# Interleaving projection tiles with memory tiles in the preparation of a delta rule

## The chip, the core and the metric

The kernel runs on one core of a Trainium2 chip. The metric is device time in microseconds of one execution. A profiled execution shows each engine: PE (matmuls) with PEld (its weight loads), DVE (elementwise), ACT (activations and casts), POOL and SP, the last two here mostly issuing DMAs.

## The reference

One layer of a streaming encoder for 1024 prompt tokens and 8 x 16 sample tokens (T = 1152 columns). Only this part matters here:

```python
lru_x, lru_y, swa_p, rw, gl = jnp.split(xn @ w_in[l], IN_SPLITS, axis=-1)
q, k, v = jnp.split(swa_p, ...)                       # sliding-window attention, a later stage
k, v = jnp.split(rmsnorm(mem, g) @ w_mem_kv, 2, -1)   # memory K and V, 256 columns, a later stage
...                                                   # rw: the delta rule
a = jax.nn.sigmoid((a0 + al @ a2))                    # from the low-rank inputs wl, al, gl
kk = kk / jnp.maximum(jnp.sqrt(jnp.sum(kk * kk, axis=-1, keepdims=True)), 1e-12)
bonus = jnp.sum(rf * kh * r_k, axis=-1, keepdims=True) * vh
```

## The kernel before

The program is a row of stages. The stage of this change, `stage_prepare`, does two things on the same engines.

**The projection.** All tiles of input weights (128 output features x 1024) stand in one list of the class `Units`. A tile is loaded raw (512 KB, `load`, on SP), cast to a high part (`split_hi`, L163, on ACT), and the rest is made the low part (`split_lo`, L167, on DVE). Raw, high and low parts have two buffers each, by the tile's number modulo 2. A unit is a tile times one block of columns: 24 matmuls in two halves of 12, hi·x_hi and hi·x_lo for eight k first, then lo·x_hi for eight k. The first half waits for the high part alone, the fifth matmul of the second half for the low part. A projection tile (`x`) has three units of 384 columns, a memory tile (`mem`) one unit of 256. Two PSUM banks alternate between units; DVE empties a unit (`empty`, L1114 or L1110) into one of two staging tiles, and SP stores it to HBM. I call the six projection tiles of the stage q0 to q5, and the memory tiles m0 to m5; m6 and m7 are multiplied at the stage's end and emptied in the next stage. In before q0 to q5 come first, at slots 0 to 35 of the stage, and m0 to m5 at slots 36 to 47, two slots each.

**The bodies.** Twelve bodies x = 0 to 11 (three column blocks of four features) prepare the delta rule. Work is put into slots: body x has its slot at 10 + 3x. There PE turns v, and DVE does `sums` (scan) and `keys`, ending in `rk` (L1072); a slot later ACT does `decays` (three exponentials); two slots later PE does `spread` and the bonus sum (which needs `rk`), and DVE does `mixed` (seven operations); four slots later PE turns k and b. The low-rank products (`rate_loras`, `gate_and_norm`) run two bodies and more ahead. When the fourth norm of a column block is summed, ACT takes roots, DVE inverts them, and the next block's low-rank inputs are loaded (`load_loras`, L889, on SP) and activated in place (`lora_inputs`, tanh and sigmoid, on ACT); the next `rate_loras` on PE waits for them. In before that is in slots 10 and 11 for the second block, 22 and 23 for the third.

**Order.** Each engine runs its queue in order. In a slot PE does the projection half first and then the small products; ACT does the high cast last; DVE empties first and makes the low part last; SP loads weights first. `hi_at` puts the high cast at `min(last[j-2]+2, first[j]-2)`, `lo_at` one slot later, and `load_at` loads tile j+2 in the slot of tile j's low part. That load waits for this low part, since both use one raw buffer:

```python
def load(self, eng, j):
    if j >= 2:
        eng.wait_ge(self.rest, j - 1)
    eng.dma_start(self.raw[j % 2][:], self.tiles[j][0]).then_inc(self.arrived[j % 2], 16)
```

Everything that stands behind this load in SP's queue waits too.

Of the kernel before, what the change touches and what calls it, by code (L numbers as in the profile page):

```python
# [30 lines left out]
KM = MIX // P  # L31
# [766 lines left out]
def stage_prepare(nc, env, io):  # L798
# [10 lines left out]
    with Stage(nc, "prepare") as st:  # L809
# [11 lines left out]
        z_tiles = {j: Z_Q + i for i, j in enumerate(j for j in range(len(dense.tiles)) if START <= dense.first[j] < END and dense.tiles[j][1] == "x")}  # L821
        units = {s + 1: u for s, (u, second) in dense.half_at.items() if second and START <= s < END}
# [49 lines left out]
        with nc.Block() as block:  # L872
            @block.sync
            def _(sp):
# [21 lines left out]
                for h in SLOTS:  # L896
                    if h in dense.load_at:
                        dense.load(sp, dense.load_at[h])
                    if h - 1 in units:
                        u = units[h - 1]  # L900
                        j, col, n = dense.units[u]
                        sp.wait_ge(dense.used, u + 1)
                        if u < first_mem:
                            sp.dma_start(io["z"][z_tiles[j], :, col:col + n], staging[ring_of[u] % 2][:]).then_inc(S(f"z_stored{ring_of[u] % 2}"), 16)
                        else:
                            i = u - first_mem
                            sp.dma_start(io["o_mem"][:, i], kv[i % 2]).then_inc(S(f"kv_stored{i % 2}"), 16)
                            sp.dma_start(io["kv"][:, i], kv[i % 2]).then_inc(S(f"kv_stored{i % 2}"), 16)
                    for x in at(LORA_AT, h - 2):
                        if feat(x) == KM - 1 and x < UNITS - 1:  # L910
                            load_loras(chunk_of(x) + 1)
# [3 lines left out]
                for s in range(2):  # L915
                    sp.wait_ge(S(f"z_stored{s}"), 16 * (z_units // 2))
                    sp.wait_ge(S(f"kv_stored{s}"), 32 * (len(mem_units) // 2))
# [46 lines left out]
            def _(act):  # L964
# [50 lines left out]
                for h in SLOTS:  # L1015
# [15 lines left out]
                    if h in dense.hi_at:  # L1031
                        dense.split_hi(act, dense.hi_at[h])

            @block.vector
            def _(dve):
# [64 lines left out]
                def empty(u):  # L1100
                    _, col, n = dense.units[u]
# [2417 lines left out]
```

## Time and profile before

| | |
|---|---|
| median of 3 runs | 2646.37 us (2640.04 to 2649.09) |
| the profiled execution's own time | 2645.22 us |
| its span | 2643.4 us |
| busy: PE, PEld, DVE, ACT, POOL | 94%, 89%, 58%, 38%, 11% |
| mean granted TensorE clock | 0.976 |
| `stage_prepare`, from SP's first load to the next stage's | 342.31 to 528.98 us |

The busy shares are means over stages of different kinds. The stage's first four projection halves (q0, two units) run at the end of the stage ahead, from 332 us. Slot 6 begins at 350.69 us, slot 14 at 386.12, slot 36 at 473.09. A matmul's duration in the trace contains its pipeline; what PE needs for a piece of work is read from the distance between starts. Rows of time give start, duration, engine, line, operation, output and inputs, count, and in brackets the idle time before and what ended it.

### The profile page before, as it was taken

The numbers are of one execution on the slowest core, as the hardware profiler recorded it, in microseconds if no ns is written. First come the engines' busy times: TensorE is split into PE (matmuls) and PEld (weight loads), VectorE is DVE, ScalarE is ACT, GpSimd is POOL, SyncE is SP. The second block draws the span as 40 slices with busy tenths as digits, with TensorE's granted clock in tenths as the row PEclk, the third lists the DMA queues.
The fourth block names the chain that finished last, engine by engine and source line by source line (L and its number), as shares of the span: only waits on it lengthen the run. The fifth ranks groups of instructions, "written<-read, shape, count | busy, mean of one in ns | idle before, by whom it ended". The sixth has DMA issues, their size and how long they took to land. (4 is left out here: it accounts for less than half of the span.)

```text
span 2643.4 us, 49282 instructions
## 1 busy us (share of the span) xinstructions
PE 2497.8 (94%) x20438; PEld 2349.2 (89%) x20438; DVE 1534.2 (58%) x2371; ACT 1002.1 (38%) x1657; POOL 303.9 (11%) x582
## 2 busy tenths in 40 slices
PE   8999989767999999997999998899999999999997
PEld 6999967656998899986999997799998999999997
DVE  5656547655445555455573555388736886468863
ACT  5233157443233333333133322355434554345542
POOL 0111213300000000000002100111112111123310
PEclk9999999888999999998999999899999999999999
DMA  4222357665233223217674455434444334443343
GB/s 153 75 68 67 110 171 244 232 176 153 91 97 97 90 79 105 85 57 245 192 222 136 157 183 183 137 120 128 131 141 161 127 128 137 143 158 127 128 126 96
DMA packets 214446, 360.40 MB, mean 136 GB/s; under 512 B 46080, under 2 KB 150784, under 8 KB 213440
## 3 DMA queue, kind: packets, MB, share of 16 engines
q1 hardware_dynamic: 201840, 332.87, 39.6%
q0 software_dynamic: 6144, 21.24, 2.1%
q10 hardware_dynamic: 6240, 3.15, 0.4%
q8 instruction: 162, 2.65, 0.4%
q14 instruction: 60, 0.49, 0.1%
HBM read 279.44 MB, written 78.66 MB: 135 GB/s over the span
## 5 line engine op out<-in xcount | busy, mean ns | idle before, releaser
L2162 ACT CAST ffn_shared_w_hi<-ffn_shared_w_raw 128x1024 fp32r<-128x1024 f32 (+2 forms) x284 | 283.3, 998 | 576.6 <-PE ffn_bank L2185 396.3
L2169 DVE TENSOR_TENSOR ffn_shared_w_lo<-ffn_shared_w_raw,ffn_shared_w_hi 128x1024 fp32r<-128x1024 f32 (+2 forms) x284 | 328.0, 1156 | 201.0 <-ACT ffn_shared_w_hi L2162 200.4
L2185 PE MATMUL ffn_bank<-ffn_shared_x_hi,ffn_shared_w_hi 128*128 128x384 f32 x1248 | 424.0, 340 | 15.0 <-PEq L111 5.6
L2185 PE MATMUL ffn_bank<-ffn_shared_x_lo,ffn_shared_w_hi 128*128 128x384 f32 x1248 | 421.1, 337 | 0.0
L2185 PE MATMUL mix_bank<-mix_operand,ffn_shared_w_hi 128*128 128x384 f32 x1344 | 270.5, 338 | 19.2 <-DVE mix_operand L2595 19.1
L2185 PEld LDWEIGHTS mix_bank<-mix_operand,ffn_shared_w_hi 128*128 128x128 f32 x1344 | 237.5, 189 | 22.8 <-DVE ffn_shared_w_lo L2169 13.5
L2185 PEld LDWEIGHTS ffn_bank<-ffn_shared_x_hi,ffn_shared_w_hi 128*128 128x128 f32 x1248 | 237.5, 190 | 18.5 <-issue 11.9
L2185 PE MATMUL ffn_bank<-ffn_shared_x_hi,ffn_shared_w_lo 128*128 128x384 f32 x1248 | 247.7, 335 | 0.0
L2185 PEld LDWEIGHTS ffn_bank<-ffn_shared_x_lo,ffn_shared_w_hi 128*128 128x128 f32 x1248 | 237.5, 190 | 0.8 <-issue 0.3
L194 PE MATMUL delta_dense<-x_hi,win_win_hi 128*128 128x384 f32 x576 | 213.2, 370 | 12.7 <-PEq L111 9.7
L2185 PEld LDWEIGHTS ffn_bank<-ffn_shared_x_hi,ffn_shared_w_lo 128*128 128x128 f32 x1248 | 220.0, 188 | 0.0
L194 PE MATMUL delta_dense<-x_lo,win_win_hi 128*128 128x384 f32 x576 | 196.5, 341 | 0.0
L194 PE MATMUL inproj_dense<-x_hi,win_win_hi 128*128 128x384 f32 x528 | 181.7, 344 | 9.3 <-DVE x_lo L605 9.3
L194 PE MATMUL inproj_dense<-x_lo,win_win_hi 128*128 128x384 f32 x528 | 179.1, 339 | 0.0
L2185 PE MATMUL ffn_bank<-ffn_h_hi,ffn_shared_w_hi 128*128 128x384 f32 x528 | 176.4, 334 | 0.0
L2185 PE MATMUL ffn_bank<-ffn_h_lo,ffn_shared_w_hi 128*128 128x384 f32 x528 | 176.4, 334 | 0.0
L2185 PE MATMUL mix_bank<-mix_operand,ffn_shared_w_lo 128*128 128x384 f32 x672 | 148.4, 336 | 0.0
L194 PEld LDWEIGHTS delta_dense<-x_hi,win_win_hi 128*128 128x128 f32 x576 | 109.8, 191 | 24.6 <-issue 17.3
L163 ACT CAST win_win_hi<-win_win_raw 128x1024 fp32r<-128x1024 f32 x68 | 71.0, 1044 | 134.5 <-PE inproj_dense L194 127.1
L2185 PEld LDWEIGHTS mix_bank<-mix_operand,ffn_shared_w_lo 128*128 128x128 f32 x672 | 120.2, 189 | 0.2 <-DVE ffn_shared_w_lo L2169 0.2
L194 PE MATMUL delta_dense<-x_hi,win_win_lo 128*128 128x384 f32 x576 | 112.9, 338 | 0.0
L2185 PE MATMUL ffn_bank<-ffn_h_hi,ffn_shared_w_lo 128*128 128x384 f32 x528 | 112.2, 334 | 0.0
(366 smaller groups left out, 4583.8 us busy)
## 6 DMA issues: line engine op xcount, KB each, us to landing
ffn_shared_w_raw<-in_w_up SPq DMA_DIRECT2D x132, 512.0 KB, 3.5
win_win_raw<-in_w_in SPq DMA_DIRECT2D x52, 512.0 KB, 3.9
ffn_shared_w_raw<-in_w_down SPq DMA_DIRECT2D x48, 512.0 KB, 3.5
scratch_gates<-delta_gates SPq DMA_DIRECT2D x72, 192.0 KB, 4.0
mix_pieces<-scratch_gates SPq DMA_DIRECT2D x72, 192.0 KB, 3.0
ffn_shared_w_raw<-in_w_xq SPq DMA_DIRECT2D x24, 512.0 KB, 3.6
ffn_shared_w_raw<-in_w_xo SPq DMA_DIRECT2D x24, 512.0 KB, 3.6
scratch_features<-prepare_a_r_b_k POOLq DMA_DIRECT2D x12, 768.0 KB, 4.3
```

The lines of the kernel that those rows point to most:

```text
L163: act.copy(self.hi[j % 2][:], self.raw[j % 2][:]).then_inc(self.rounded, 1)
L194: mm = pe.matmul(self.bank(u, banks), w[j % 2][:, k, :], x[:, k, col:col + n], start=(i == 0), stop=(i == len(products) - 1), skip_group_c ...
L2162: act.copy(self.hi[s][:, 0:kt], self.raw[r][:, 0:kt]).then_inc(self.rounded, 1)
L2169: dve.tensor_tensor(self.lo[s][:, 0:kt], self.raw[r][:, 0:kt], self.hi[s][:, 0:kt].bitcast(F32), ALU.subtract).then_inc(self.rest, 1)
L2185: mm = pe.matmul(bank, w[s][:, k, :], x[k][n], start=(start and i == 0), stop=(stop and i == len(products) - 1), skip_group_check=True)
```

## The change

Memory tile i now follows projection tile i: q_i at slots 8i to 8i+5, m_i at 8i+6 and 8i+7, so all twelve still end at slot 47. In the tile list they alternate, so every q has one buffer of raw, high and low parts, and every m the other. The high cast of q_{i+1} moves to slot 8i+6 (it waits until q_i's last unit is done), its low part to 8i+7; m_{i+1} is cast at 8i+9 and gets its low part at 8i+10. Both kinds of units share one count of stores. The `lora_inputs` of the next block move on ACT from slot 10 (22), ahead of `decays`, to the end of slot 11 (23), behind it; `load_loras` moves to the front of its slot on SP. That a unit begins on the high part is so in before as well. The amount of matmuls, casts, bodies and DMAs is the same.

```diff
-        mem_units = [u for u in sorted(units.values()) if dense.units[u][0] not in z_tiles]
-        env["first_mem_unit"] = first_mem = mem_units[0]
-        z_units = first_mem - min(units.values())
+        in_order = sorted(units.values())
+        stores_of = lambda u: 1 if dense.units[u][0] in z_tiles else 2
+        def staged_before(i):
+            return 16 * sum(stores_of(u) for u in in_order[i % 2:i:2])
...
                 for h in SLOTS:
+                    for x in at(LORA_AT, h - 2):
+                        if feat(x) == KM - 1 and x < UNITS - 1:
+                            load_loras(chunk_of(x) + 1)
                     if h in dense.load_at:
                         dense.load(sp, dense.load_at[h])
...
-                            if x < UNITS - 1:
-                                lora_inputs(chunk_of(x) + 1)
                     for x in at(BODY_AT, h - 1):
                         decays(x)
...
                     if h in dense.hi_at:
                         dense.split_hi(act, dense.hi_at[h])
+                    for x in at(LORA_AT, h - 2):
+                        if feat(x) == KM - 1 and x < UNITS - 1:
+                            lora_inputs(chunk_of(x) + 1)
...
+                        dve.wait_ge(S(f"staging_stored{i % 2}"), staged_before(i))
...
-    for i, f in enumerate(range(Z_Q, Z_RW)):
-        tiles.append((io["w_in"][f], "x", three(begin + 6 * i)))
-    early, held = 6, CARRY // 2
+    early, held = Z_RW - Z_Q, CARRY // 2
...
         if i < early:
-            part = (begin + 36 + 2 * i, begin + 37 + 2 * i)
+            tiles.append((io["w_in"][Z_Q + i], "x", three(begin + 8 * i)))
+            part = (begin + 8 * i + 6, begin + 8 * i + 7)
```

Three places of the order. First SP's queue around the load of the second block's low-rank inputs (`prepare_lora_in`), slots 3 to 11; `win_win_raw` is a weight load, `scratch_z`, `out_o_mem` and `scratch_kv` are stores of staged units. Before:

```order
L904 DMA scratch_z<-prepare_z0 128x384
L904 DMA scratch_z<-prepare_z1 128x384
L904 DMA scratch_z<-prepare_z0 128x384
L157 DMA win_win_raw0<-in_w_in 128x1024
L904 DMA scratch_z<-prepare_z1 128x384
L904 DMA scratch_z<-prepare_z0 128x384
L889 DMA prepare_lora_in<-scratch_z 128x2x384
```

And now:

```order
L912 DMA scratch_z<-prepare_z1 128x384
L157 DMA win_win_raw0<-in_w_in 128x1024
L912 DMA scratch_z<-prepare_z0 128x384
L915 DMA out_o_mem<-prepare_z1 128x256
L915 DMA scratch_kv<-prepare_z1 128x256
L157 DMA win_win_raw1<-in_w_mem_kv 128x1024
L893 DMA prepare_lora_in<-scratch_z 128x2x384
```

The load of m2 (`win_win_raw1`, slot 10) now stands directly ahead of the low-rank inputs (slot 11); before, the last weight load ahead of them was that of slot 8, with two stores between.

Second, DVE in slots 10 to 12, around the inverse norms of the first block and the `rk` of body 0. Before:

```order
L1076 TENSOR_SCALAR prepare_norms<-prepare_norms 8x384
L1079 RECIPROCAL prepare_inverse_norms<-prepare_norms 8x384
L1052 SCALAR_TENSOR_TENSOR prepare_decay0<-masks,prepare_sw0 128x384
L1057 TENSOR_TENSOR prepare_sw0<-prepare_decay0,prepare_sw0 128x384
L1068 SCALAR_TENSOR_TENSOR prepare_a_r_b_k0<-prepare_asig0,vec 128x384
L1069 SCALAR_TENSOR_TENSOR prepare_a_r_b_k0<-prepare_a_r_b_k0,prepare_r_k_v0 128x384
L1072 SCALAR_TENSOR_TENSOR prepare_rk<-prepare_r_k_v0,vec,prepare_a_r_b_k0 128x384
L1114 TENSOR_TENSOR prepare_z1<-carried1,x_rs 128x384
```

And now:

```order
L1080 TENSOR_SCALAR prepare_norms<-prepare_norms 8x384
L1083 RECIPROCAL prepare_inverse_norms<-prepare_norms 8x384
L1056 SCALAR_TENSOR_TENSOR prepare_decay0<-masks,prepare_sw0 128x384
L1061 TENSOR_TENSOR prepare_sw0<-prepare_decay0,prepare_sw0 128x384
L1072 SCALAR_TENSOR_TENSOR prepare_a_r_b_k0<-prepare_asig0,vec 128x384
L1073 SCALAR_TENSOR_TENSOR prepare_a_r_b_k0<-prepare_a_r_b_k0,prepare_r_k_v0 128x384
L1076 SCALAR_TENSOR_TENSOR prepare_rk<-prepare_r_k_v0,vec,prepare_a_r_b_k0 128x384
L167 TENSOR_TENSOR win_win_lo1<-win_win_raw1,win_win_hi1 128x1024
L1111 TENSOR_TENSOR prepare_z1<-carried1,x_rs 128x384
```

The low part of m1 (`win_win_lo1`), for which the load of m2 waits, now stands behind `rk` of body 0.

Third, ACT in slots 10 to 12, from the roots to the rates of body 4 (`prepare_sw4`). Before:

```order
L996 ACTIVATE prepare_norms<-prepare_norm_sums 8x384
L967 ACT_TABLE_LOAD
L967 ACTIVATE prepare_lora_in<-prepare_lora_in 64x384
L968 ACT_TABLE_LOAD
L968 ACTIVATE prepare_lora_in<-prepare_lora_in 128x384
L1012 COPY prepare_v_tok<-prepare_work2 128x384
L1003 ACT_TABLE_LOAD
L1003 ACTIVATE prepare_growth<-prepare_decay0 128x384
L1005 ACTIVATE prepare_decay0<-prepare_decay0 128x384
L1006 ACTIVATE prepare_sw0<-prepare_sw0 128x384
L975 ACT_TABLE_LOAD
L975 ACTIVATE prepare_sw4<-prepare_work0,vec 128x384
```

And now:

```order
L999 ACTIVATE prepare_norms<-prepare_norm_sums 8x384
L1015 COPY prepare_v_tok<-prepare_work2 128x384
L1006 ACT_TABLE_LOAD
L1006 ACTIVATE prepare_growth<-prepare_decay0 128x384
L1008 ACTIVATE prepare_decay0<-prepare_decay0 128x384
L1009 ACTIVATE prepare_sw0<-prepare_sw0 128x384
L970 ACTIVATE prepare_lora_in<-prepare_lora_in 64x384
L971 ACT_TABLE_LOAD
L971 ACTIVATE prepare_lora_in<-prepare_lora_in 128x384
L978 ACTIVATE prepare_sw4<-prepare_work0,vec 128x384
```

The tanh (L970) now follows the exponentials without a table load, and the rates follow the sigmoid without one: two loads fewer.

## Rows read from the trace of the kernel before

**Rows 1.** The page, part 5: line, engine, operation, count, busy us and mean ns.

```profile
L163 ACT CAST win_win_hi<-win_win_raw 128x1024 fp32r<-128x1024 f32 x68 | 71.0, 1044 | 134.5 <-PE inproj_dense L194 127.1
```

**Rows 2.** Slots 36 to 47: busy PE, PEld, DVE, ACT, POOL, clock, DMA share, GB/s.

```profile
473.09:517.12 44.03, 35.26 (x196) 29.33 (x194) 36.95 (x64) 16.69 (x30) 18.05 (x29) 0.81 0.66 232
```

**Rows 3.** Timeline of PE: its three longest idle times in that stretch.

```profile
477.98 0.72 PE L1131 MATMUL prepare_work<-prepare_rk,masks 128*128 128x384 f32 x1 [2.38 <-DVE prepare_rk L1072]
...
486.66 0.39 PE L194 MATMUL carried<-mem_hi,win_win_lo 128*128 128x256 f32 x1 [1.90 <-DVE win_win_lo L167]
...
506.94 0.58 PE L194 MATMUL carried<-mem_hi,win_win_lo 128*128 128x256 f32 x1 [4.49 <-DVE win_win_lo L167]
```

**Rows 4.** The same columns for three stretches at half the clock.

```profile
478.34:481.60 3.26, 3.26 (x14) 2.81 (x13) 3.16 (x8) 0.33 (x1) 0.00 (x0) 0.50 0.00 0
488.80:492.00 3.20, 3.20 (x11) 2.59 (x12) 3.10 (x6) 0.00 (x0) 0.00 (x0) 0.51 0.79 247
505.80:515.50 9.70, 8.56 (x29) 6.65 (x30) 6.58 (x11) 0.70 (x1) 2.43 (x3) 0.50 0.48 162
```

**Rows 5.** Timeline of PE: first matmul of a half, and of what follows it.

```profile
386.12 0.42 PE L194 MATMUL carried<-x_hi,win_win_hi 128*128 128x384 f32 x1
...
388.31 0.27 PE L1157 MATMUL prepare_work<-masks,prepare_a_r_b_k 128*128 128x128 f32 x1
...
492.62 0.36 PE L194 MATMUL carried<-mem_hi,win_win_hi 128*128 128x256 f32 x1
...
494.14 0.27 PE L1157 MATMUL prepare_work<-masks,prepare_a_r_b_k 128*128 128x128 f32 x1
```

**Rows 6.** Timeline of SP, ACT, DVE and PE, slots 10 to 12.

```profile
372.02 0.37 SPq L889 DMA_DIRECT2D prepare_lora_in<-scratch_z  x1
...
376.15 1.28 ACT L968 ACT_TABLE_LOAD   x1
377.45 0.52 ACT L968 ACTIVATE prepare_lora_in<-prepare_lora_in 128x384 f32<-128x384 f32 x1
...
379.75 0.62 DVE L1072 SCALAR_TENSOR_TENSOR prepare_rk<-prepare_r_k_v,vec,prepare_a_r_b_k 128x384 f32<-128x384 f32 x1
...
380.43 0.59 PE L1131 MATMUL prepare_work<-prepare_rk,masks 128*128 128x384 f32 x1 [2.17 <-DVE prepare_rk L1072]
...
381.27 0.59 PE L1131 MATMUL prepare_work<-prepare_lora_in,prepare_w_a 64*128 64x384 f32 x2
```

**Rows 7.** Line L889, the loads of the low-rank inputs: DMA issue to landing.

```profile
DMA to landing us min/median/max: 3.1/3.2/4.8
```

**Rows 8.** Timeline of DVE, one body: `mixed`, `sums`, `keys`, a low part, an emptying.

```profile
478.31 0.55 DVE L1086 TENSOR_TENSOR prepare_a_r_b_k<-prepare_r_k_v,prepare_decay 128x384 f32<-128x384 f32 x1
...
482.01 0.68 DVE L1052 TENSOR_TENSOR_SCAN prepare_decay<-masks,prepare_sw 128x256 f32<-128x256 f32 x1
...
485.38 1.22 DVE L167 TENSOR_TENSOR win_win_lo<-win_win_raw,win_win_hi 128x1024 fp32r<-128x1024 f32 x1
486.52 0.42 DVE L1110 TENSOR_TENSOR prepare_z<-carried,mem_rs 128x256 f32<-128x256 f32 x1
```

**Rows 9.** Timeline of ACT and PE, slots 14 to 16: copies, exponentials, next half.

```profile
388.84 0.48 ACT L1012 COPY prepare_k_tok<-prepare_work 128x384 f32<-128x384 f32 x1 [1.01 <-PE prepare_work L1157]
...
392.00 0.51 ACT L1006 ACTIVATE prepare_sw<-prepare_sw 128x384 f32<-128x384 f32 x1
...
393.69 0.44 PE L194 MATMUL carried<-x_hi,win_win_hi 128*128 128x384 f32 x1
```

**Rows 10.** Timeline of PE, DVE and SP: the stage's end.

```profile
518.94 0.39 PE L194 MATMUL carried<-mem_hi,win_win_hi 128*128 128x256 f32 x1 [1.56 <-ACT win_win_hi L163]
...
521.18 0.42 DVE L1110 TENSOR_TENSOR prepare_z<-carried,mem_rs 128x256 f32<-128x256 f32 x1 [6.22 <-DMA scratch_kv<-prepare_z]
...
522.77 0.33 SPq L157 DMA_DIRECT2D win_win_raw<-in_w_mem_kv  x1
...
528.98 0.33 SPq L230 DMA_DIRECT2D windows_sink<-in_sink  x1
```

More of the change, by code:

```diff
@@ L821, in stage_prepare @@
         z_tiles = {j: Z_Q + i for i, j in enumerate(j for j in range(len(dense.tiles)) if START <= dense.first[j] < END and dense.tiles[j][1] == "x")}
+        env["mem_row"] = mem_row = {j: i for i, j in enumerate(j for j in range(len(dense.tiles)) if dense.tiles[j][1] == "mem")}
         units = {s + 1: u for s, (u, second) in dense.half_at.items() if second and START <= s < END}
@@ L901, in _ @@
                         j, col, n = dense.units[u]
+                        slot = ring_of[u] % 2
                         sp.wait_ge(dense.used, u + 1)
-                        if u < first_mem:
-                            sp.dma_start(io["z"][z_tiles[j], :, col:col + n], staging[ring_of[u] % 2][:]).then_inc(S(f"z_stored{ring_of[u] % 2}"), 16)
-                        else:
[L906 to L911, printed above, removed]
+                        if j in z_tiles:
+                            sp.dma_start(io["z"][z_tiles[j], :, col:col + n], staging[slot][:]).then_inc(S(f"staging_stored{slot}"), 16)
+                        else:
+                            for dst in (io["o_mem"], io["kv"]):
+                                sp.dma_start(dst[:, mem_row[j]], kv[slot]).then_inc(S(f"staging_stored{slot}"), 16)
                     for x in at(BODY_AT, h - 3):
@@ L915, in _ @@
                 for s in range(2):
-                    sp.wait_ge(S(f"z_stored{s}"), 16 * (z_units // 2))
-                    sp.wait_ge(S(f"kv_stored{s}"), 32 * (len(mem_units) // 2))
+                    sp.wait_ge(S(f"staging_stored{s}"), 16 * sum(stores_of(u) for u in in_order[s::2]))
             @block.gpsimd
@@ L1100, in empty @@
                 def empty(u):
[L1101 removed]
+                    j, col, n = dense.units[u]
                     i = ring_of[u]
                     dve.wait_ge(dense.ready, u + 1)
[L1104 to L1114 removed]
+                    if i >= 2:
+                        dve.wait_ge(S(f"staging_stored{i % 2}"), staged_before(i))
+                    if j in z_tiles:
+                        tt(staging[i % 2][:], dense.bank(u, dense_banks), rs[:, col:col + n], ALU.mult).then_inc(dense.used, 1)
+                    else:
+                        tt(kv[i % 2], dense.bank(u, dense_banks), env["mem_rs"][:], ALU.mult).then_inc(dense.used, 1)
                 for h in SLOTS:
@@ L1351, in stage_windows @@
         units = {s + 1: u for s, (u, second) in dense.half_at.items() if second and START <= s < END}
-        first_unit, first_tile = min(units.values()), env["first_mem_unit"]
+        first_unit, row_of = min(units.values()), lambda u: env["mem_row"][dense.units[u][0]]
         WINDOW_AT = {c: START + 2 + 2 * c for c in range(NCH)}
@@ L1376, in _ @@
                         sp.wait_ge(dense.used, u + 1)
[L1377 to L1378 removed]
+                        sp.dma_start(io["o_mem"][:, row_of(u)], kv[i % 2][:]).then_inc(S(f"kv_stored{i % 2}"), 16)
+                        sp.dma_start(io["kv"][:, row_of(u)], kv[i % 2][:]).then_inc(S(f"kv_stored{i % 2}"), 16)
                     for c in at(WINDOW_AT, h - 6):
```

12 lines of the change are left out of this document (removed).

## The prediction

> **What bounds the kernel now.** I read the page first: PE is busy almost throughout, but that share is a mean over stages, and the chain of what ended last lies wholly in the feed-forward part. So the stage is read by itself: busy time by stretch, then the timelines of the four engines slot by slot. Through slots 14 to 35 PE runs with little idle time and at full clock. The last stretch, slots 36 to 47, is different: it takes 44.03 us, PE's clock is 0.81, and DVE is busy for 36.95 us [rows 2]. PE waits there three times for DVE, once for an `rk` and twice for the low part of a memory tile, 2.38 + 1.90 + 4.49 = 8.8 us [rows 3]. Behind each wait comes a stretch at half the clock (1.2 instead of 2.4 GHz), with 3.26, 3.20 and 8.56 us of busy PE [rows 4]; half of these 15.0 us is lost, 7.5 us. The loss is 16.3 us, and PE's own work in the stretch 44.0 - 16.3 = 27.7 us.
>
> Why DVE is late there: a body costs it 3.70 us for `mixed` (478.31 to 482.01) and 3.37 us for `sums` and `keys` (to 485.38); a low part takes 1.14 us and an emptying some 0.4 us [rows 8]. Memory tiles take two slots each, so in the three slots of a body fall 1.5 low parts and 1.5 emptyings: 7.07 + 1.7 + 0.6 = 9.4 us. PE needs in three slots 3 x 1.52 us for halves [rows 5] and (27.7 - 12 x 1.52) / 4 = 2.4 us for the rest of a body, 6.9 us. DVE sets the pace, and PE idles.
>
> **The change part by part.** The sum is made against the profiled execution, 2645.2 us; the median of the three runs is 1.2 us above it.
>
> *The last stretch.* Slots 36 to 47 now hold eight projection halves and four memory halves. A projection half takes PE 2.19 us, a memory half 1.52 us, 0.67 us less [rows 5]. PE's work becomes 27.7 + 8 x 0.67 = 33.1 us. DVE now has a low part every four slots: 7.07 + 0.9 + 0.7 = 8.6 us in three slots, against PE's 6.1 + 2.4 = 8.5 us. The two queues are even, so waits get small, not nil. I walked both queues through the four bodies with these durations: `rk` of body 8 comes through roots and inverse as before, and the half ahead of its wait is 0.67 us longer, so 2.38 becomes 1.7 us; `rk` of body 9 is 0.7 us late; the low part of q5, behind `mixed` of body 9, is 1.2 us late. That is 3.6 us. Behind a wait of 2.17 us the clock held (its matmul lasts 0.59 us, that of 477.98 0.72) [rows 3, 6], behind one of 1.90 it fell [rows 3, 4]; I take one such stretch, 1.6 us. 33.1 + 3.6 + 1.6 = 38.3 instead of 44.0: **-5.7 us**, between -7.3 (no half clock) and -2.5 (one behind each wait).
>
> *The earlier slots.* Eight memory halves stand where projection halves stood (slots 6, 7, 14, 15, 22, 23, 30, 31). PE is the bound there, so seven give 0.67 us each, 4.7 us; that of slot 23 only lengthens a wait for an `rk` behind an inverse, and gives nothing. Against this stands the high cast of q2 at the end of slot 14, which may only be made when q1 is done. ACT begins its copies 0.53 us after PE's turn of k begins (388.31 to 388.84), ends the exponentials at 392.51 [rows 5, 9], and casts in 1.04 us [rows 1]: 5.24 us from the turn. PE needs 393.69 - 388.31 = 5.38 us to the next half but one [rows 5, 9], now 0.67 less, 4.71: a wait of 0.5 us. The casts of q1, q3 and q4 do not stand behind exponentials in their slot, and have cover. So **-4.2 us**, from -4.7 to -2.7 (0.5 us at four tiles).
>
> *The low-rank inputs of the second block.* Here the change adds a wait. Slot 10 gives SP the load of m2, and that waits for the low part of m1, which DVE makes last in slot 10, behind the inverse, `sums` and `keys` of body 0. Queued behind the waiting load on SP is the load of the low-rank inputs; ACT's tanh waits for that, PE's products of body 4 for ACT, and behind them on PE all else. In before that load left at 372.02, held by no weight load, and the products ran at 381.27, directly behind the bonus sum [rows 6]. Now: `rk` of body 0 ended at 380.37 [rows 6], 1.34 us earlier for slots 6 and 7, 379.0; low part to 380.2; weight load and then the inputs issued by 380.6. Their landing took 3.1 to 4.8 us [rows 7]; with 512 KB just ahead in the queue I take 4.8: 385.4. The tanh (as long as the sigmoid, 0.52), a table load and the sigmoid make 2.4 us [rows 6], so PE goes on at 387.8 instead of 381.27 - 1.34 = 379.9: **+7.9 us**, 6.2 with the median landing, up to 9.6 if the weights delay it by as much again. Nothing hides this, since PE's queue has nothing ahead of these products, and PE has no slack later to take it back.
>
> The table load lasts 1.28 us, and the sigmoid starts 0.02 us behind its end [rows 6]. The Trainium skill's page "ScalarE: Activation LUTs", section "What ACT_TABLE_LOAD costs", puts a switch at 2.66 us, with a drain of 1.38; by that this term would be 1.4 us larger. The row shows no drain, and the row decides.
>
> *The clock behind that wait.* PE is idle for 7.9 us. Behind 2.38 us of idle time came 3.26 us of half clock, behind 4.49 us 8.56 us [rows 3, 4]. That costs 1.6 to 4.3 us of the dense work that follows; the trace shows no case that is nearer, and I take the middle, **+3.0 us**.
>
> *The third block's inputs.* Their load leaves in slot 23 ahead of the weights, so it is not held. ACT begins the tanh later, behind the exponentials, and saves two table loads of 1.28 us. The products of body 8 come later, the norm behind them earlier: 0, from -1.3 to +1.3.
>
> *The end.* The emptying of m5 waited 6.22 us for the store of m3, which stood on SP behind a weight load that waited for a low part; the low part of m6 came after it, then at once SP's load at 522.77, the store of m5, and with its landing the next stage at 528.98 [rows 10]. Now SP has no weight load between q5's stores, so this emptying is early, and the low part of m6 follows its high part (PE started on that at 518.94 [rows 10]) at 520.1 instead of some 522.7. Load, store and next stage come 2.6 us earlier: **-2.6 us**, at least the 1.7 us for which PE idled before that low part's products.
>
> Stores, the shared count and the order of HBM rows cost nothing: each emptying finds the store of two units ago issued some four slots earlier, and DVE's wait there is covered by its waits for ACT. If that cover went, a landing of 4.8 us would show as a wait before an emptying.
>
> **The sum**: -5.7 - 4.2 + 7.9 + 3.0 + 0 - 2.6 = -1.6 us. 2645.2 - 1.6 = 2643.6 us, no change that can be told: about 0.3% (7.9 us) is what a measurement of this kernel can tell from none.
>
> **The rivals.**
>
> *The wait for the low-rank inputs is covered.* Then both of its terms fall away: -5.7 - 4.2 - 2.6 = -12.5, 2632.7 us, faster. For it: the walk is one chain over four engines, and a step read wrongly in it breaks the whole. Against it: the order puts the load behind m2's, and m2's behind a low part that no engine can make before `rk`. Chance 0.18.
>
> *The last stretch does not get shorter.* The tiles alternate, but the body's 7.07 us on DVE and the late low part of q5 keep PE waiting as before, so the change does not do what it says: its term is 0, and the time 2645.2 + 4.1 = 2649.3 us, still no change. Against it: 9.4 us becomes 8.6. Chance 0.10.
>
> *High casts too late, slower.* All projection tiles share one buffer now, so a cast can only begin when the tile ahead is done, with two memory halves as cover. If ACT gets to it 2 us after PE needs it, and half clock follows (1.6 us), four tiles cost 14.4 us instead of 0.5: 2645.2 - 1.6 + 13.9 = 2657.5 us. It begins to decide where ACT's copies, table load, exponentials and cast exceed PE's 4.71 us by more than the 0.5 us that I counted. For it: they do already at q2. Against it: only q2 and q5 have exponentials ahead. Chance 0.10.
>
> **How the numbers follow.** My forecast has 0.62. Its own ends are -8.1 (6.2 + 1.6 - 4.7 - 7.3 - 2.6 - 1.3) and +8.3 (9.6 + 4.3 - 2.7 - 2.5 - 1.7 + 1.3), not likely all at once; runs of one kernel spread over 9 us. The range reaches from near the faster rival, 2634, to above the second, 2652. Faster by over 0.3%: 0.18 and 0.02 from the forecast's lower end, 0.20. Within: 0.70. Slower: 0.10.
>
> **What would show it.** Of the changed kernel, the timeline of PE should show some 8 us of idle time before the products of body 4, released by ACT's sigmoid, with SP's load of the inputs directly behind the weight load and half clock after it. Slots 36 to 47 should take some 38 us, with waits under 2 us and a clock above 0.9. The emptying of m5 should not wait for a store. If the idle time at body 4 is under 3 us, the faster rival is right; if idle times before q2 to q5 end on a high cast and exceed 2 us each, the slower.

## The result and the profile after

The changed kernel takes 2650.18 us (median of 20 runs, 2643.86 to 2655.41); the kernel before takes 2644.08 us (20 runs) beside it. The ratio is 1.0022, 95% interval [1.0015, 1.003]: slower by 0.22%, some 6 us. The profiled execution took 2646.93 us, its span is 2645.1 us. The forecast was 1.6 us faster, no change that can be told. So the time stands inside the range, but the sign is wrong, and the measurement can tell it.

Where the time went is read from the stage alone, in one execution of each kernel; there the stage shows 4.2 of the 6.1 us between the medians. Four instructions that both kernels have cut it into pieces: PE's `rk` product of body 0, its turn of k of body 0, its norm product of body 11, its turn of k of body 11; the end is SP's first load of the next stage. The forecast's terms, put into the same pieces (us, after minus before; of the seven memory halves at 0.67 us two stand ahead of the first mark, one between the first two marks, four behind; the stretch of the -5.7 begins two slots behind norm 11):

| piece | forecast | before | after | difference |
|---|---|---|---|---|
| up to the `rk` product of body 0 | -1.3 | 380.43 | 379.06 | -1.4 |
| to the turn of body 0 | +10.2 (7.9 + 3.0 - 0.7) | 7.88 | 16.83 | +8.9 |
| to the norm product of body 11 | -2.2 (-2.7 + 0.5 + 0) | 80.97 | 85.16 | **+4.2** |
| to the turn of body 11 | -5.7 | 47.27 | 40.21 | -7.1 |
| to the next stage | -2.6 | 12.43 | 11.90 | **-0.5** |
| sum | -1.6 | | | +4.2 |

The other stages of this pair of traces make up a difference of -2.5 us, which the medians don't repeat. The first piece is measured from the start of the span and holds the stages ahead: the kernels below that have this same order of tiles reach its mark at 378.06 to 380.93 us, so its agreement to 0.1 us says little.

The first wait, in the timeline of SP, ACT and PE (start, us, engine, line, operation; in brackets the idle time ahead and what ended it). It answers [rows 6]:

```profile
380.16 0.33 SPq L157 DMA_DIRECT2D win_win_raw<-in_w_mem_kv  x1
380.54 0.43 SPq L893 DMA_DIRECT2D prepare_lora_in<-scratch_z  x1
...
385.58 0.52 ACT L970 ACTIVATE prepare_lora_in<-prepare_lora_in 64x384 f32<-64x384 f32 x1 [6.77 <-DMA prepare_lora_in<-scratch_z]
386.12 1.28 ACT L971 ACT_TABLE_LOAD   x1
387.41 0.52 ACT L971 ACTIVATE prepare_lora_in<-prepare_lora_in 128x384 f32<-128x384 f32 x1
...
387.99 1.65 PE L1130 MATMUL prepare_work<-prepare_lora_in,prepare_w_a 64*128 64x384 f32 x4 [8.02 <-ACT prepare_lora_in L971]
```

The load of the inputs stands directly behind the weight load; tanh, table load and sigmoid follow the landing, and PE's four products follow the sigmoid. They start at 387.99, forecast 387.8. The table load of 1.28 us starts 0.02 us behind the tanh's end and the sigmoid 0.01 us behind the load's: again no drain, against what the Trainium skill's page "ScalarE: Activation LUTs", section "What ACT_TABLE_LOAD costs", adds for one.

Stretches of the same trace (busy PE, PEld, DVE, ACT, POOL, then the granted clock):

```profile
379.98:381.18 1.20, 0.00 (x0) 0.00 (x0) 1.20 (x4) 0.00 (x0) 0.00 (x0) 1.00 0.19 20
381.20:387.99 6.79, 0.00 (x1) 0.00 (x1) 6.07 (x11) 2.33 (x3) 0.00 (x0) 0.50 0.85 266
388.00:391.40 3.40, 3.40 (x10) 2.32 (x11) 0.00 (x0) 1.55 (x3) 0.00 (x0) 0.50 0.05 17
391.40:395.89 4.49, 4.49 (x27) 3.30 (x26) 0.56 (x1) 0.96 (x2) 1.01 (x2) 1.00 0.11 44
438.87:444.20 5.33, 5.33 (x18) 3.80 (x18) 5.16 (x10) 1.55 (x3) 0.00 (x0) 0.68 0.78 222
481.05:521.26 40.21, 38.15 (x211) 32.55 (x211) 35.57 (x62) 16.11 (x30) 18.34 (x29) 0.96 0.62 232
```

Half the clock follows the 8 us for 3.40 us, a loss of 1.7 us, not 3.0. The clock had fallen already 1.2 us into the wait, and 6.8 us at half clock lie within it, where PE had nothing to do. The second block is not the only one that waits: at 438.87 the third has a clock of 0.68. The last row is the piece with the last stretch: its clock is 0.96; the same piece of the kernel before has 0.82. Slots 36 to 47 alone, up to the first product of slot 48, took 45.85 us before (473.09 to 518.94) and take 38.78 now (484.86 to 523.64).

What the forecast did not have, first in the timeline of PE:

```profile
417.40 0.81 PE L1150 MATMUL prepare_norm_sums<-prepare_squares,masks 128*8 128x384 f32 x2 [1.73 <-ACT prepare_squares L989]
438.87 1.36 PE L1130 MATMUL prepare_work<-prepare_lora_in,prepare_w_a 64*128 64x384 f32 x4 [1.14 <-ACT prepare_lora_in L971]
467.08 0.81 PE L1150 MATMUL prepare_norm_sums<-prepare_squares,masks 128*8 128x384 f32 x2 [1.00 <-ACT prepare_squares L989]
481.05 0.81 PE L1150 MATMUL prepare_norm_sums<-prepare_squares,masks 128*8 128x384 f32 x2 [2.31 <-ACT prepare_squares L989]
```

And in that of ACT, ahead of those squares:

```profile
416.73 0.61 ACT L989 ACTIVATE prepare_squares<-prepare_r_k_v,vec 128x384 f32<-128x384 f32 x1 [1.98 <-DMA prepare_r_k_v<-scratch_z]
...
465.48 1.04 ACT L163 CAST win_win_hi<-win_win_raw 128x1024 fp32r<-128x1024 f32 x1
466.41 0.62 ACT L989 ACTIVATE prepare_squares<-prepare_r_k_v,vec 128x384 f32<-128x384 f32 x1
...
480.38 0.61 ACT L989 ACTIVATE prepare_squares<-prepare_r_k_v,vec 128x384 f32<-128x384 f32 x1 [2.56 <-DMA prepare_r_k_v<-scratch_z]
```

Three times PE waits for the squares of k: 5.0 us, where the kernel before has one such wait of 1.56 us. Two of them stand behind a load of r, k and v, one behind the high cast of q4. SP's queue shows the loads:

```profile
405.07 0.33 SPq L157 DMA_DIRECT2D win_win_raw<-in_w_in  x1
405.45 0.43 SPq L912 DMA_DIRECT2D scratch_z<-prepare_z  x1
406.00 0.38 SPq L887 DMA_DIRECT2D prepare_r_k_v<-scratch_z  x1
...
471.38 0.33 SPq L157 DMA_DIRECT2D win_win_raw<-in_w_in  x1
471.76 0.87 SPq L912 DMA_DIRECT2D scratch_z<-prepare_z  x1
472.74 0.47 SPq L887 DMA_DIRECT2D prepare_r_k_v<-scratch_z  x1
```

Each stands behind a weight load that waited for a low part, and is then slow to land: 10.7 us for the one issued at 406.00, 7.6 for that at 472.74. Line L887, issue to landing:

```profile
DMA to landing us min/median/max: 3.9/7.1/10.7
```

In the kernel before it was 3.9/4.3/8.8 us. Five of the twelve loads leave together at the stage's start and are slow in both kernels (5.8 to 10.1 us); the seven later ones took 3.9 to 4.3 us before, and here 3.9 to 6.1 but for these two. So there are two theories. **The held queue**: what costs is order on in-order queues, weights ahead of small loads on SP, activations behind others on ACT. **The alternation itself**: DVE and ACT get work in a worse rhythm, and queues only show where.

### The profile page after: what moved, and what is told of

The parts are those of the page before. It is cut to its first block and busy times, and to the rows that moved or that the text cites. A ratio compares the mean times of both kernels' runs of the same rounds, so it can differ in the third digit from the quotient of the medians.

```text
span 2645.1 us, 49277 instructions
## 1 busy us (share of the span) xinstructions
PE 2494.0 (94%) x20438; PEld 2345.3 (89%) x20438; DVE 1534.2 (58%) x2371; ACT 996.9 (38%) x1653; POOL 304.7 (12%) x582
## 5 line engine op out<-in xcount | busy, mean ns | idle before, releaser
L2161 ACT CAST ffn_shared_w_hi<-ffn_shared_w_raw 128x1024 fp32r<-128x1024 f32 (+2 forms) x284 | 283.3, 998 | 573.7 <-PE ffn_bank L2184 387.8
```

The source lines that it names most:

```text
L2161: act.copy(self.hi[s][:, 0:kt], self.raw[r][:, 0:kt]).then_inc(self.rounded, 1)
```

## The experiments

All ratios are against the kernel before, run beside them. The pieces are those of the table above, from each kernel's profiled execution (us).

| kernel | median | ratio, 95% | to turn 0 | to norm 11 | to turn 11 | to next stage |
|---|---|---|---|---|---|---|
| before | | 1 | 7.88 | 80.97 | 47.27 | 12.43 |
| after | 2650.18 | 1.0022 [1.0015, 1.003] | 16.83 | 85.16 | 40.21 | 11.90 |
| e1_loras_ahead | 2641.72 | 0.9986 [0.9974, 0.9998] | 10.14 | 83.30 | 40.33 | 11.79 |
| e2_rkv_ahead | 2647.62 | 1.0008 [0.9998, 1.0018] | 16.60 | 83.24 | 41.59 | 12.08 |
| e3_both_ahead | 2640.01 | 0.9984 [0.9971, 0.9998] | 9.96 | 82.37 | 40.52 | 12.14 |
| e4_late_mix | 2649.36 | 1.0020 [1.0008, 1.0032] | 12.08 | 83.85 | 44.17 | 13.97 |
| e5_inputs_early | 2643.80 | 0.9998 [0.9982, 1.0014] | 7.20 | 86.24 | 40.79 | 12.32 |
| e6_stores_ahead | 2648.05 | 1.0011 [1.0, 1.0022] | 17.23 | 85.15 | 40.28 | 11.54 |
| e8_inputs_moved_alone | 2645.78 | 1.0005 [0.9994, 1.0017] | 11.91 | 83.03 | 47.35 | 12.67 |
| e9_all_ahead | 2640.62 | 0.9979 [0.9969, 0.999] | 9.98 | 88.17 | 40.48 | 11.05 |
| e10_inputs_behind_cast | 2636.94 | 0.9971 [0.9959, 0.9982] | 7.21 | 82.89 | 40.56 | 11.19 |
| e11_late_mix_all | 2639.23 | 0.9975 [0.9963, 0.9986] | 7.89 | 83.24 | 44.68 | 10.21 |
| e12_old_order_all | 2641.70 | 0.9989 [0.998, 0.9999] | 10.60 | 82.34 | 46.67 | 11.12 |

**The load of the inputs ahead of the weights.**

```diff
-                    for x in at(LORA_AT, h - 2):
+                    for x in at(LORA_AT, h - 1):
                         if feat(x) == KM - 1 and x < UNITS - 1:
                             load_loras(chunk_of(x) + 1)
```

> The changed kernel with one edit: SP issues the load of the next block's low-rank inputs one slot earlier, in slots 10 and 22, ahead of the weight load that waits for a low part; nothing else moves. Theory of the held queue (a weight load that waits on SP holds the loads behind it): the load leaves at some 372 us, at the fourth gate product, instead of 380.54; ScalarE's tanh then follows the exponentials of body 0 (end 378.82), so that the products of body 4 run at 381.2 to 381.5 instead of 387.99; of PE's 8.02 us of idle time 1.0 to 1.5 stay, and the 3.4 us at half clock behind it go: 8 to 9 us less than the changed kernel, some 2642 us, 0.999 of the kernel before. Rival (the alternation itself is what costs, by the order in which VectorE and ScalarE get their work, and body 4 is only the first place where it shows): the products of body 4 come earlier, but later waits grow by the same, and the stage's end moves by less than 3 us: some 2648 us, 1.0015.

One line takes the loss away: 0.9986, some 9.5 us less than the changed kernel by the ratios, 8.5 by the medians. It moves the loads of both blocks; 6.7 us are gained up to the turn of body 0 and 1.9 behind it. The timeline of ACT and PE:

```profile
378.71 0.51 ACT L970 ACTIVATE prepare_lora_in<-prepare_lora_in 64x384 f32<-64x384 f32 x1
...
381.11 1.01 PE L1130 MATMUL prepare_work<-prepare_lora_in,prepare_w_a 64*128 64x384 f32 x2 [0.41 <-ACT prepare_lora_in L971]
```

The tanh waits for no DMA, and PE runs at 381.11. The half clock, though, did not go as expected: it is 0.50 from 378.10 to 384.90, and with it this piece is 10.14 us, not the 7.2 that it takes at the full clock in e10_inputs_behind_cast below. No later wait grew: the last two pieces are as in the changed kernel. The alternation as such does not eat the gain.

**The loads of r, k and v ahead of the weights.**

```diff
                 for h in SLOTS:
...
+                    for x in at(BODY_AT, h - 2):
+                        if x + RING < UNITS:
+                            load_rkv(x + RING)
                     if h in dense.load_at:
                         dense.load(sp, dense.load_at[h])
...
-                    for x in at(BODY_AT, h - 3):
-                        if x + RING < UNITS:
-                            load_rkv(x + RING)
```

> The changed kernel with one edit: SP issues each body's load of r, k and v one slot earlier and ahead of that slot's weight load and stores, so that no weights stand just ahead of it in the queue. Theory of the held queue: the loads of bodies 6 and 11, which landed 10.7 us and 7.6 us after their issue, land in 4 to 5 us; the waits of ScalarE's squares for them (1.98 and 2.56 us) and PE's waits for the squares of those bodies (1.73 and 2.31 us) go, the one of body 10 (1.00 us, behind a high cast on ScalarE) stays: 4 us less than the changed kernel, some 2646 us, 1.0007 of the kernel before. Rival (ScalarE's casts and table loads ahead of the squares are what makes them late): the squares begin less than 0.7 us earlier and the time stays at 1.0022. The idle time of 8 us ahead of body 4 stays in both.

> Both edits in one kernel: the loads of the low-rank inputs and of r, k and v leave SP one slot earlier and ahead of the weight loads. Theory of the held queue: the gains add, 8.5 + 4 = 12.5 us less than the changed kernel, some 2637.5 us, 0.9975 of the kernel before, which would make the alternation a gain of what I had forecast for its other terms. Rival (alternation itself costs, SP's order only shows where): 3 to 6 us less than the changed kernel, 0.9995 to 1.001.

In e2_rkv_ahead the loads of bodies 6 and 11 leave at 402.75 and 466.35 and land in 3.9 and 4.1 us, ACT's squares wait for none, and of PE's three waits only the 1.00 us behind the cast is left. The third block, in the timeline of PE, gave some of it back:

```profile
437.95 1.01 PE L1130 MATMUL prepare_work<-prepare_lora_in,prepare_w_a 64*128 64x384 f32 x2 [3.26 <-ACT prepare_lora_in L971]
```

What was 1.14 us is 3.26. The gain is 3.7 us by the ratios, as expected (in the pieces 1.9 us up to norm 11, of which the last stretch takes 1.4 back). The two edits together gain 10 us, not 12.5: in e3_both_ahead PE waits 1.14 us for the sigmoid of the second block and 1.93 us for that of the third, waits that the longer ones had in part covered.

**The store of the emptied bank ahead of the weights.**

```diff
-                    if h in dense.load_at:
-                        dense.load(sp, dense.load_at[h])
-                    if h - 1 in units:
-                        u = units[h - 1]
+                    if h in units:
+                        u = units[h]
...
+                    if h in dense.load_at:
+                        dense.load(sp, dense.load_at[h])
```

> The changed kernel with one edit: on SP each store of an emptied bank stands in the slot of its emptying and ahead of that slot's weight load, instead of one slot later and behind it. Theory of the held queue, at the stage's end: m5 is emptied at 522.42, but its two stores leave at 525.25 to 526.77, behind the load of m8 that waits for the low part of m6, and the next stage waits for them until 533.16. Now they leave at 522.5 to 523.5 and land in 4.9 to 6.4 us, by 528.4 to 529.9; the stage ends 3 to 5 us earlier, some 2646 us, 1.0007 of the kernel before. The 8 us ahead of body 4 stay. Rival (the landing is set by the weights and by GpSimd's stores of the last body that share the queues): the stores leave earlier and land as late as before, and the stage's end moves by less than 1.5 us.

The rival's number came, not its reason: the last piece falls from 11.90 to 11.54 us, but the stores did land earlier. (The profile counts GpSimd's stores, 1.38 MB from 522 to 536 us, in a queue of their own, q0; SP's transfers are in q1.) SP's waits at the stage's end in the changed kernel (us in all, times, longest):

```profile
SPq L920 <- DMA scratch_kv<-prepare_z: 4.2, 1, 4.2
SPq L111 <- PEq L111: 0.9, 1, 0.9
SPq L876 <- PEq L876: 0.3, 1, 0.3
```

And in e6_stores_ahead:

```profile
SPq L876 <- PEq L876: 2.5, 1, 2.5
SPq L920 <- DMA scratch_kv<-prepare_z: 2.2, 1, 2.2
```

The wait for the store fell by 2.0 us, and the wait at the stage's closing (L876) for the other engines grew by 2.2. The last of these is GpSimd: it waits until its stores of the turned k and b have landed (L964, until 529.1 us here and 530.2 in e6_stores_ahead), then drains for 2.52 us. The drains at L876 of PE's weight loads, GpSimd and SP (ns, then the start in us), in the changed kernel:

```profile
L876 PEldq DRAIN  x1: 2345/2345/2345, 527.4 to 527.4; - x1
L876 POOLq DRAIN  x1: 2517/2517/2517, 529.4 to 529.4; - x1
L876 SPq DRAIN  x1: 7/7/7, 531.8 to 531.8; - x1
```

And in e6_stores_ahead:

```profile
L876 PEldq DRAIN  x1: 2345/2345/2345, 528.8 to 528.8; - x1
L876 POOLq DRAIN  x1: 2517/2517/2517, 530.4 to 530.4; - x1
L876 SPq DRAIN  x1: 7/7/7, 530.7 to 530.7; - x1
```

In the changed kernel GpSimd and SP are done within 0.1 us of each other, at 531.9 and 531.8; in e6_stores_ahead SP is done at 530.7, PE at 531.1 and GpSimd at 532.9. In the kernel before, SP came last:

```profile
L872 POOLq DRAIN  x1: 2517/2517/2517, 523.1 to 523.1; - x1
L872 SPq DRAIN  x1: 7/7/7, 527.7 to 527.7; - x1
```

So an earlier store of m5 alone can gain no more. By the ratios e6_stores_ahead is still 2.9 us faster than the changed kernel (1.0011 and 1.0022), near the theory's 3 to 5; the pieces of its trace don't show that, and it stays open.

**ACT's two activations.** In e5_inputs_early they stand as in the kernel before; in e8_inputs_moved_alone the kernel before has this part of the change alone, together with the place of `load_loras` in its slot. The edit of e5_inputs_early, against e3_both_ahead:

```diff
                             roots(chunk_of(x))
+                            if x < UNITS - 1:
+                                lora_inputs(chunk_of(x) + 1)
...
-                    for x in at(LORA_AT, h - 2):
-                        if feat(x) == KM - 1 and x < UNITS - 1:
-                            lora_inputs(chunk_of(x) + 1)
```

> The kernel with both loads ahead (the label e3_both_ahead) with one more edit, on ScalarE: the tanh and the sigmoid of the next block's low-rank inputs stand where they stood in the kernel before, right behind the square root of the norms, instead of behind the exponentials and the high cast. Theory (the move of these two activations behind the exponentials is a cost of its own, which the forecast put at zero): in e3_both_ahead PE still waits 1.14 us at 380.96 and 1.93 us at 430.87 for the sigmoid, each time shortly behind a wait for an rk, and some 4 us at half clock follow each time; ScalarE waits for VectorE ahead of the exponentials anyway, so the activations are free there. The waits go and most of the half clock with them: 3 to 8 us less than e3_both_ahead, some 2635 us, 0.9965 of the kernel before. Rival (ScalarE now waits itself for the load, and the exponentials and the rates stand behind that): the wait moves from PE's low-rank products to its waits for rk or squares, and the time stays within 2 us of e3_both_ahead, 0.998.

> The kernel before with one part of the change alone: on SP the load of the next block's low-rank inputs first in its slot, on ScalarE the tanh and the sigmoid behind the exponentials and the high cast; the tiles stand as before, all projection ahead of all memory. Theory (the move on ScalarE costs by itself): the load leaves as in the kernel before, at some 372 us; the tanh follows the exponentials of body 0 (end some 381.1), so PE waits about 1.1 us for the sigmoid at body 4 and again at body 8, and up to 4 us of half clock (2 us lost) can follow: 2 to 6 us more than the kernel before, 1.001 to 1.002. Rival (the activations are hidden in either place and all the loss of the changed kernel is SP's): within 1 us of the kernel before.

Moved alone, they show the waits foreseen, in the timeline of PE:

```profile
382.53 1.01 PE L1132 MATMUL prepare_work<-prepare_lora_in,prepare_w_a 64*128 64x384 f32 x2 [1.15 <-ACT prepare_lora_in L968]
434.44 1.01 PE L1132 MATMUL prepare_work<-prepare_lora_in,prepare_w_a 64*128 64x384 f32 x2 [1.03 <-ACT prepare_lora_in L968]
```

The profiled execution is 6.4 us longer in the four pieces, but the median is only 1.3 us above the kernel before, with an interval from -1.6 to +4.5 us: the waits are shown, their size in the time is not.

e5_inputs_early is a miss, 0.9998 instead of 0.9965. Its second block is as expected (7.20 us to the first turn, no wait for the sigmoid), and the third is worse, in the timeline of ACT and PE:

```profile
426.58 0.52 ACT L970 ACTIVATE prepare_lora_in<-prepare_lora_in 64x384 f32<-64x384 f32 x1 [4.16 <-DMA prepare_lora_in<-scratch_z]
...
429.20 1.05 ACT L163 CAST win_win_hi<-win_win_raw 128x1024 fp32r<-128x1024 f32 x1
...
430.30 0.69 PE L194 MATMUL carried<-x_hi,win_win_hi 128*128 128x384 f32 x1 [8.17 <-ACT win_win_hi L163]
```

ACT waits 4.16 us for the load, the cast of q3 stands behind, and PE waits 8.17 us for the cast. So there is a reason to move the activations behind the cast: in the alternating order a cast falls into the slot in which the third block's inputs arrive.

**Both kept apart.** e9_all_ahead has all loads and stores ahead of the weights and the activations as in e5_inputs_early. e10_inputs_behind_cast differs from it in their place, the end of slots 10 and 22:

```diff
-                            if x < UNITS - 1:
-                                lora_inputs(chunk_of(x) + 1)
...
                         dense.split_hi(act, dense.hi_at[h])
+                    for x in at(LORA_AT, h - 1):
+                        if feat(x) == KM - 1 and x < UNITS - 1:
+                            lora_inputs(chunk_of(x) + 1)
```

> e5_inputs_early and the stores ahead of the weight loads (as in e6_stores_ahead) in one kernel: on SP nothing stands behind a weight load that waits for a low part but the next slot's work. Theory: the gains add, some 4 us less than e5_inputs_early, 2631 us, 0.995 of the kernel before. Rival (a store that waits for its emptying now holds the loads of r, k and v and the weights): the end comes earlier, but squares or high casts come later, and the time is that of e5_inputs_early or more.

> The kernel with everything ahead of the weight loads (e9_all_ahead) with one edit on ScalarE: the tanh and the sigmoid of the next block's low-rank inputs stand at the end of slots 10 and 22, behind the copy of v and behind the high cast of q3, and no longer ahead of them. In e9_all_ahead ScalarE itself waited 3.86 us for the third block's inputs, the cast of q3 stood behind that, and PE waited 7.89 us for it, with half clock behind. Theory (each wait on an in-order engine costs what is queued behind it, and nothing else): the cast leaves ScalarE first, PE's wait of 7.89 us shrinks to some 0.4 us and the waits for the sigmoid to under 1 us: 7 to 10 us less than e9_all_ahead, some 2632 us, 0.9955 of the kernel before. Rival (those 7.89 us were cover for something else that is late in the same place, such as the inverse of the norms or rk): PE waits as long for rk of body 4 and the time falls by less than 3 us, 0.997 or more.

e9_all_ahead took 0.9979, not 0.995; its 7.89 us for the cast of q3 are those of e5_inputs_early. Its median is 3 us better than that kernel's, while its pieces are 3 us longer; 2.8 of these stand in the first piece, where the clock was half in this trace and full in that of e5_inputs_early. In e10_inputs_behind_cast the cast comes first and PE's wait for it is short, in the timeline of PE:

```profile
420.76 0.44 PE L194 MATMUL carried<-x_hi,win_win_hi 128*128 128x384 f32 x1 [0.37 <-ACT win_win_hi L163]
425.53 1.65 PE L1130 MATMUL prepare_work<-prepare_rk,masks 128*128 128x384 f32 x2 [1.57 <-DVE prepare_rk L1076]
428.44 1.37 PE L1130 MATMUL prepare_work<-prepare_lora_in,prepare_w_a 64*128 64x384 f32 x2 [1.27 <-ACT prepare_lora_in L971]
```

It is the fastest kernel here, 0.9971 of the one before: 7.7 us faster, with the same alternation that cost 6 us. From e9_all_ahead the time fell by less than expected, 3.7 us by the medians and 2.1 by the ratios instead of 7 to 10, though by 7.8 in the pieces. The ratio is the rival's (0.997 or more, the theory had 0.9955), its reason is not what happened: PE's wait for `rk` of body 4 is 1.57 us, not 7.89.

**Other orders of tiles.** The edit of e4_late_mix; e11_late_mix_all has the same, e12_old_order_all other slots.

```diff
+    mem_slot = {0: 24, 1: 32, 2: 34, 3: 42, 4: 44, 5: 46}
+    q_slot = {0: [(0, 0), (6, 1), (12, 2), (18, 3)], 1: [(26, 4)], 3: [(36, 5)]}
...
         if i < early:
-            tiles.append((io["w_in"][Z_Q + i], "x", three(begin + 8 * i)))
-            part = (begin + 8 * i + 6, begin + 8 * i + 7)
+            part = (begin + mem_slot[i], begin + mem_slot[i] + 1)
+            for s, f in q_slot.get(i, []):
+                tiles.append((io["w_in"][Z_Q + f], "x", three(begin + s)))
```

> The changed kernel with another order of tiles and nothing else: the projection tiles q0 to q3 in slots 0 to 23 as in the kernel before, and memory tiles mixed in only behind them: m0 q4 m1 m2 q5 m3 m4 m5 in slots 24 to 47. No weight load that waits for a memory tile's low part stands ahead of the second block's inputs. Theory (VectorE's load per body sets the pace of the last stretch, and the early alternation only costs): slots 0 to 23 run as before, with the products of body 4 directly behind the bonus sum; behind them VectorE has 12 memory halves spread over 24 slots instead of 12, of the 16.3 us that PE lost in the last stretch of the kernel before to waits and half clock about half goes: 6 to 9 us less than the kernel before, some 2636 us, 0.997. Rival (the gain of the last stretch came from whole alternation, with two slots of memory against six of projection, and m3 m4 m5 in a row keep PE waiting for low parts as before): the time is that of the kernel before, 0.999 to 1.001.

> The kernel e10_inputs_behind_cast with the old order of tiles and nothing else: q0 to q5 in slots 0 to 35, m0 to m5 in slots 36 to 47, with SP's loads and stores ahead of the weight loads and ScalarE's activations at the end of slots 10 and 22. It tells what the alternation of tiles is worth by itself. Theory (the alternation gains what the forecast gave its other terms, some 7 us in the last stretch and up to 4 ahead of it, and only the queues took it back): this kernel stays within 3 us of the kernel before, some 2643 us, 0.9995, and 8 to 11 us above e10_inputs_behind_cast. Rival (the gain is the queues' alone and the alternation gains nothing): the same time as e10_inputs_behind_cast within 2 us.

> The kernel e10_inputs_behind_cast with the tile order of e4_late_mix: q0 to q3 in slots 0 to 23, then m0 q4 m1 m2 q5 m3 m4 m5. In e4_late_mix PE waited 1.14 us for the sigmoid at body 4 and again at body 8, with half clock behind both, 2.28 us for the squares of body 9 or 10 and 2.96 and 2.54 us for the low parts of m4 or m5 and m6. Theory (in-order queues): the first three go, the low parts of the last memory tiles in a row stay: 5 to 8 us less than e4_late_mix, some 2642 us, 0.9985 of the kernel before, and slower than e10_inputs_behind_cast by 5 to 10 us. Rival (late mixing is as good as alternation once the queues are clear): within 2 us of e10_inputs_behind_cast.

e4_late_mix was a miss, 1.0020 instead of 0.997. It kept ACT's moved activations, and paid for them in the first piece (12.08 us); with m3, m4, m5 in a row PE waited 2.96 us for a low part among them and 2.54 for that of m6. With the queues in order, e11_late_mix_all comes within 1 to 2.3 us of full alternation (by ratio and by median), which twelve runs of each can't tell apart, as its rival had it. e12_old_order_all is the control: the old order with all the queue edits takes 0.9989. (Its pieces are no shorter in sum; its first mark comes earlier, 376.50 instead of 380.43, which one execution does not settle.) So of the 7.7 us of e10_inputs_behind_cast some 2.9 are the queues' in the old order, and 4.8 the alternation's, less than the 8 to 11 expected. The twelve runs of each set against each other give 4.8 us with a 95% interval from 1.5 to 8.2 (medians of resampled runs), so the alternation's gain is clear of noise. The piece with the last stretch, 46.67 against 40.56 us, shows it without the noise of the other stages, in one execution of each: 6.1 us.

## Why the prediction was wrong

*The second block's inputs* (+7.9): right, in mechanism and size; 8.02 us of idle time, products at 387.99. e1_loras_ahead shows that this load's place in SP's queue carries the slowdown.

*The half clock behind it* (+3.0): right in kind, 1.7 us in size. The forecast took the middle of two stretches behind shorter waits; here 6.8 us at half clock fell into the wait itself.

*The last stretch* (-5.7): right in kind, 1.4 us larger in size; -7.1. Of the walk's waits, `rk` of body 8 has 1.42 us (1.7 foreseen), that of body 9 none (0.7), the low part of q5 0.64 (1.2), and one stretch at half the clock was taken and came: 0.96 over 40.21 us is 1.6 us lost.

*The earlier slots and the third block* (-4.2 and 0): **this step failed.** In the piece from the first turn to norm 11 it gave -2.2 us, and +4.2 was measured, 6.4 us off. The high casts were sized nearly right (0.41 us for q2, for which 0.5 was taken, and 0.37 for q3, which was to have cover), so the slower rival was not what happened. What was missing:

- Weight loads hold all that SP has behind them. The forecast followed the load of the low-rank inputs, not those of r, k and v, which stand behind the loads of q3 and q5. With the cast of q4, of which the forecast asked only whether the cast itself comes in time and not what stands behind it on ACT, PE's waits for squares are 5.0 us instead of 1.56: 3.5 us. That SP's order is the cause of the two behind loads is shown by e2_rkv_ahead.
- The activations on ACT, set to 0 for the third block, cost 1.14 us at 438.87. Early activations, though, cost 8 us there (e5_inputs_early).
- Behind that wait the clock is 0.68 over 5.33 us, 1.7 us lost, for which the forecast had no term. That the activations are its cause is not shown: in e1_loras_ahead the same two waits (1.56 us for `rk`, 1.15 for the sigmoid) kept the full clock, and in e12_old_order_all the wait for `rk` alone, 1.50 us, was followed by half of it.

3.5 + 1.1 + 1.7 = 6.3 of the 6.4 us. The stretches behind those waits, first of e1_loras_ahead, then of e12_old_order_all (columns as above):

```profile
429.82:437.00 7.18, 6.03 (x27) 3.68 (x28) 7.01 (x13) 4.02 (x7) 0.44 (x1) 1.00 0.64 164
...
427.10:433.60 6.50, 6.50 (x16) 4.34 (x17) 3.04 (x6) 6.41 (x11) 1.68 (x3) 0.50 0.26 102
```

*The end* (-2.6): only 0.5 us of it came. The emptying of m5 no longer waits and the weight load is only 1.23 us behind PE's first product of m6 (523.64 to 524.87), where [rows 10] have 3.83. PE's m7 is 2.0 us nearer to the turn. But the stores of m5 leave last, 525.25 to 526.77, and GpSimd, which the forecast did not follow, closes the stage no sooner than SP, at 531.9; in the kernel before it was done at 525.6 and SP at 527.7. So moving the stores gains 0.4 us more and not the rest.

*The sum* is 5.8 us off in this pair of traces: 6.4 + 2.1 - 1.3 - 1.4. By the medians it is 7.7 us off; where the other 1.9 us arise is not shown. That the time still lies inside the range is the range's width, no merit of the sum. And that the second rival's 2649.3 us is within 1 us of the median is luck, since the last stretch did get shorter. The three rivals (the wait covered, the last stretch as before, casts 2 us late) are all refuted by rows above; what decided was a fourth, of the kind that the forecast had priced once and not looked for again.

## What to carry to other kernels

When an order of work moves a wait on an in-order queue, list everything that this queue issues behind it, for every place where the wait now stands, not only for the first that is found: here the one load cost 8 us and two others 4. Put a load that waits for a late event behind the small loads of its slot, and an activation that waits for a transfer behind the casts that others wait for. A reordering is judged with and without the queues put in order: the same alternation was 6 us slower than the kernel before and, with four edits of order, 8 us faster.

## What the runs showed of the hardware

The granted clock does not follow from the wait alone. PE's wait for `rk` of body 0 is 2.15 to 2.17 us in each of four kernels and the same products follow; in the kernel before and in e10_inputs_behind_cast the clock stays at 1.00, in e9_all_ahead and e12_old_order_all it is 0.57 and 0.58 over the 7 us that follow. That stretch of e10_inputs_behind_cast (columns as above):

```profile
379.20:386.20 7.00, 7.00 (x36) 4.72 (x37) 6.86 (x12) 4.51 (x8) 1.59 (x3) 1.00 0.50 111
```

And of e12_old_order_all:

```profile
376.50:383.50 7.00, 7.00 (x20) 4.65 (x20) 6.51 (x12) 3.54 (x6) 0.19 (x1) 0.58 0.22 64
```

That is 3 us in the first piece of the table (7.2 against 10.6, of which 0.7 is the longer half). There is one trace of each kernel, so whether the kernel or the execution decides is not shown; but the 28 runs of the kernel before beside e10_inputs_behind_cast have mean clocks from 0.973 to 0.978; the three at 0.973 took 2648.4 us in the mean, the six at 0.978 took 2641.4. So one profiled execution does not settle differences of 3 us; the medians do better.

A stretch at half the clock can begin within the wait, and costs only what PE still does in it. The wait of 4.49 us in the kernel before ended at 506.94:

```profile
502.45:505.60 3.15, 0.00 (x0) 0.00 (x0) 3.01 (x6) 2.32 (x6) 2.69 (x5) 1.00 1.02 396
505.65:506.94 1.29, 0.00 (x0) 0.00 (x1) 1.29 (x3) 0.85 (x1) 1.28 (x2) 0.50 0.95 356
506.94:515.80 8.86, 8.86 (x30) 6.95 (x31) 5.44 (x10) 0.00 (x0) 1.30 (x2) 0.50 0.44 144
```

Half the clock lasts 10.2 us here and 10.2 us around the wait of 8.02 us in the changed kernel (381.20 to 391.40). But here 1.3 us of it lie within the wait, and there 6.8. So the longer wait lost less by the clock, 1.7 us against 4.4.
